# Six operations moved within a six-layer fp32 transformer kernel on one core

## The chip, the core and the metric

The kernel runs on one core of a Trainium2 chip. Its time is the device time of one execution in microseconds (us), the median of three runs. TensorE (PE) does the matrix products, VectorE (DVE), ScalarE (ACT) and GpSimd (POOL) the element-wise work, and SyncE (SP) issues the loads of the weights.

## The reference, cut to what matters

Sequence 256, width 1024, everything in float32. Four layers of attention and gated FFN are followed by a second block: FFN, a mixer, cross attention to a memory, FFN.

```python
for layer in range(4):                       # mixer = layer % 3
    h = rmsnorm(x, attn_norm[layer])
    m = (diff_attention, stick_breaking_attention, sliding_window_attention)[layer % 3](h, ...)
    x = x + m @ w_o[layer]
    h = rmsnorm(x, ffn_norm[layer])
    x = x + conv_gated_ffn(h, w_up, conv_w, conv_b, w_down)   # (silu(gate) * val) @ w_down, F = 2752
x = rmsnorm(x, final_norm)
# second block, each step as x = x + weight * rmsnorm(f(rmsnorm(x)))
f = swiglu(h, w_gate, w_up, w_down)          # F = 2816
y = concat(moba_attention(...), multiscale_pool(...)) @ w_out
c = memory_cross_attention(h, mem_n, wq, wkv, wo)
f = swiglu(...)
```

Layers 0 and 3 are differential: a = p0 - lam * p1, o = rmsnorm(a @ v). Layer 2 is the sliding window one.

## The kernel before, in words

All activations stay in SBUF, as eight chunks of 128 channels by 256 tokens. Weights stream through in blocks of 1 MB (1024 x 256 or 256 x 1024). Each fp32 product is made of three fast matmuls: each operand is split into a rounded high part and the remainder, and `product` (L1083 to L1087) issues hi*hi, hi*lo and lo*hi. For the weights the split is two operations of 128 x 2048: ACT copies `sb_raw` to `sb_w_hi` (`split`, L887) once the block has landed and once PE is done with the block three places earlier; DVE subtracts it from `sb_raw` into `sb_w_lo` (`split`, L1651) once the high part is there. There are three slots for each of `raw`, `w_hi` and `w_lo`; SP starts the load of a block when the low part of the block three places earlier is made (L485).

The engines have their programs written out, each in its own `@block` function, and meet by semaphores only. Within an engine nothing overtakes: what stands first in the text runs first. So the text's order is the order around the change.

A mixer (`mix` of PE, `mix_act`, `mix` of DVE) goes through half blocks h = 0, 1, 2, ...: N blocks of projections, then 4 blocks of the output product with w_o, and two half blocks to a block; in a half block PE makes 8 products (24 matmuls of 256 columns). Between the half blocks stand attention's small steps, at the places of the table `AT` (L61). In differential layers N = 12 and, for each head g: `scores`, then `turn` (transposes of the combined probabilities), then `values`, then `back` (L1380 and L1390: the result, normalised by ACT's `scale_values`, is transposed back to channels). ACT's `out_hi` (L830) and DVE's `out_lo` (L1945) split what `back` left in PSUM. For h below 24 all of them use bank 3, so that `back(g)` waits until `out_lo(g - 1)` has read it. `back` stands at h = 13, 14, 15, 16 for the first four heads. On ACT and DVE a weight split stands at the end of every odd half block: block n + h//2 + 3 at h.

In the sliding layer N = 6. Its output product runs over h = 12 to 19: `out_half(i, half)` makes eight products in a half block, and of its last block all sixteen at h = 19, the first of which wait for chunk 6 and those after the first two for chunk 7. `mix_values` (L1302, L1303) makes the value product of one pair of heads; that of the last pair (g = 7) stands behind the half block h = 17. ACT's `values_hi` (L734) and DVE's `values_lo` (L1886) then make chunk 7 from it.

Between layers stand transitions. A `bridge` joins two norms: the first after layer 3 (norm without a residual, `src` is "x", with two projections of the memory on PE meanwhile), one after the first FFN of the second block, one after the mixer (both with projections meanwhile), and the last after the cross attention, where PE has nothing but 12 matmuls that only keep it busy (`keep_warm`, L1593). Each bridge begins on ACT with `exp_and_ln` (L709), a load of the table set that holds exp and ln; also every root in a mixer and in an FFN does so. FFN steps are `up(s0)` and `down(s0)` of each of the engines, PE going through 11 pairs of 128 channels twice; from s0 = 2 on, the second block's FFNs use wide matmuls of 512 columns that take all four upper banks, so that PE's `up(2)` waits in its middle for DVE to have read `up(1)`'s first result (`take(0)`, L2047, semaphore `u_free`).

## Time and profile before

| | before |
|---|---|
| median of 3 runs | 1767.79 us (1767.72 to 1768.34) |
| the profiled execution | 1768.03 us, span 1766.3 us |
| busy PE / PE weight loads / DVE / ACT / POOL | 99% / 96% / 72% / 58% / 6% |
| granted TensorE clock, mean | 0.999 |
| HBM read | 303.53 MB, mean 172 GB/s |
| a 1 MB block of w_o, of w_qkv, from issue to landing | 4.9 us, 5.4 us |
| ACT table loads | 18, 1.28 us each |

The span is the time between the first and the last instruction; 1.7 us lie around it. PE is busy nearly all the time, and a busy row of PE is one matmul from its start to its modelled end. Matmuls overlap, so the time between two starts tells more than the length of a row. In the timelines a row gives start, length, engine, line of the kernel, operation and tiles, and in brackets how long the engine sat idle before it and what ended that.

### The profile page before, as it was taken

What the parts mean: (1) busy time and instruction counts of PE and PEld (TensorE: products, weight loads), DVE (VectorE), ACT (ScalarE), POOL (GpSimd) and SP (SyncE); (2) the same over time, 40 slices, a digit from 0 to 9 for tenths busy, and PEclk for the clock granted to TensorE, in tenths of its full rate; (3) what the DMA queues carried; (4) which work ended last, traced back from release to release, by engine and by line L of the source; (5) the groups of instructions that cost most, each with busy time, mean ns of one, the idle gap of its engine ahead of it and who ended that gap; (6) DMA issues with size and microseconds to landing.
All of it is one profiled execution on the core that took longest, in us unless ns stands there. A gap on an engine that the chain in (4) does not pass through costs nothing.

```text
span 1766.3 us, 34785 instructions
## 1 busy us (share of the span) xinstructions
PE 1754.9 (99%) x13798; PEld 1688.8 (96%) x13798; DVE 1277.0 (72%) x1859; ACT 1027.7 (58%) x1538; POOL 97.6 (6%) x144
## 2 busy tenths in 40 slices
PE   9999999999999999999999999999999999999998
PEld 8999999999999999999999999999999999998887
DVE  7667868877787886787876687788666776556665
ACT  5776555666555566655566755566444655456444
POOL 3000000122000013000000000002000020000000
PEclk9999999999999999999999999999999999999999
DMA  9445654534565544565554456556555554435652
GB/s 305 148 144 163 198 189 156 189 124 142 170 211 179 184 161 155 168 215 178 169 189 143 144 174 206 181 171 209 171 189 193 164 168 135 165 122 190 196 182 95
DMA packets 238486, 306.32 MB, mean 173 GB/s; under 512 B 13762, under 2 KB 212980, under 8 KB 238332
## 3 DMA queue, kind: packets, MB, share of 16 engines
q1 hardware_dynamic: 236708, 300.27, 52.4%
q0 software_dynamic: 1552, 4.28, 0.7%
q8 instruction: 85, 1.39, 0.3%
q14 instruction: 37, 0.30, 0.1%
q10 hardware_dynamic: 104, 0.07, 0.0%
HBM read 303.53 MB, written 1.07 MB: 172 GB/s over the span
## 4 chain that ended last, share of the span: by engine, by line
PE 93%; DVE 3%; ACT 2%; issue 1%; DMA 1%; DVEq 0%; POOL 0%; ACTq 0%; POOLq 0%
PE ps L1085 26%; PE ps L1086 25%; PE ps L1087 25%; PE ps L1437 7%; PE ps L1439 3%; PE ps L1252 1%; ACT sb_w_hi L887 1%; DVE sb_w_lo L1651 1%; DMA sb_raw<-in_da_w_qkv 1%; PE ps L1272 1%; PE ps L1593 0%; PE ps L1302 0%; PE ps L1289 0%; PE ps L1244 0%; PE ps L1098 0%
## 5 line engine op out<-in xcount | busy, mean ns | idle before, releaser
L1651 DVE TENSOR_TENSOR sb_w_lo<-sb_raw,sb_w_hi 128x2048 fp32r<-128x2048 f32 x283 | 646.6, 2290 | 285.6 <-ACT sb_w_hi L887 285.0
L1085 PE MATMUL ps<-sb_a_hl,sb_w_hi 128*128 128x256 f32 x2608 | 746.9, 286 | 1.5 <-DVE sb_a_hl L1665 0.5
L1086 PE MATMUL ps<-sb_a_hl,sb_w_hi 128*128 128x256 f32 x2608 | 737.7, 283 | 0.0
L1087 PE MATMUL ps<-sb_a_hl,sb_w_lo 128*128 128x256 f32 x2608 | 737.6, 283 | 0.0
L887 ACT ACTIVATE sb_w_hi<-sb_raw 128x2048 fp32r<-128x2048 f32 x283 | 538.5, 1907 | 185.5 <-PE ps L1087 119.4
L1085 PEld LDWEIGHTS ps<-sb_a_hl,sb_w_hi 128*128 128x128 f32 x2608 | 499.6, 192 | 10.1 <-issue 6.5
L1086 PEld LDWEIGHTS ps<-sb_a_hl,sb_w_hi 128*128 128x128 f32 x2608 | 499.8, 192 | 0.4
L1087 PEld LDWEIGHTS ps<-sb_a_hl,sb_w_lo 128*128 128x128 f32 x2608 | 499.7, 192 | 0.0
L1085 PE MATMUL ps<-sb_hh,sb_w_hi 128*128 128x256 f32 x912 | 257.0, 282 | 0.0
L1086 PE MATMUL ps<-sb_hl,sb_w_hi 128*128 128x256 f32 x912 | 256.8, 282 | 0.0
L1087 PE MATMUL ps<-sb_hh,sb_w_lo 128*128 128x256 f32 x912 | 256.6, 281 | 0.0
L1022 ACT ACTIVATE sb_work<-sb_work,sb_cw 128x256 f32<-128x256 f32 (+1 forms) x176 | 96.4, 595 | 148.7 <-DVE sb_work L2047 145.9
L1437 PE MATMUL ps<-sb_a_hl,sb_w_hi 128*128 128x512 f32 x512 | 179.5, 394 | 0.7 <-DVE sb_work L2047 0.7
L1085 PEld LDWEIGHTS ps<-sb_hh,sb_w_hi 128*128 128x128 f32 x912 | 171.8, 188 | 0.5 <-issue 0.2
L1086 PEld LDWEIGHTS ps<-sb_hl,sb_w_hi 128*128 128x128 f32 x912 | 171.8, 188 | 0.0
L1087 PEld LDWEIGHTS ps<-sb_hh,sb_w_lo 128*128 128x128 f32 x912 | 171.6, 188 | 0.0
L2060 DVE SCALAR_TENSOR_TENSOR sb_work<-sb_work,sb_cw 128x255 f32<-128x255 f32 (+3 forms) x352 | 150.6, 480 | 15.4 <-ACT sb_work L1022 14.8
L1439 PE MATMUL ps<-sb_a_hl,sb_w_lo 128*128 128x256 f32 x512 | 143.1, 280 | 0.0
L1437 PEld LDWEIGHTS ps<-sb_a_hl,sb_w_hi 128*128 128x128 f32 x512 | 96.0, 187 | 22.9 <-DVE sb_work L2047 1.0
L1054 ACT ACTIVATE sb_work<-sb_work 128x256 f32<-128x256 f32 (+1 forms) x132 | 53.8, 411 | 100.0 <-DVE sb_work L2060 77.3
L1439 PEld LDWEIGHTS ps<-sb_a_hl,sb_w_lo 128*128 128x128 f32 x512 | 96.6, 189 | 0.3
L1085 PE MATMUL ps<-sb_w_hi,sb_a_hl 128*128 128x256 f32 x304 | 88.7, 292 | 0.0
(261 smaller groups left out, 1819.6 us busy)
## 6 DMA issues: line engine op xcount, KB each, us to landing
sb_raw<-in_ffn_w_up SPq DMA_DIRECT2D x102, 1024.0 KB, 5.4
sb_raw<-in_ffn_w_down SPq DMA_DIRECT2D x66, 1024.0 KB, 5.0
sb_raw<-in_da_w_qkv SPq DMA_DIRECT2D x23, 1024.0 KB, 5.4
sb_raw<-in_ffn_w_gate SPq DMA_DIRECT2D x22, 1024.0 KB, 5.3
sb_raw<-in_w_o SPq DMA_DIRECT2D x16, 1024.0 KB, 4.9
sb_raw<-in_sb_w_qkv SPq DMA_DIRECT2D x12, 1024.0 KB, 5.2
sb_raw<-in_xa_wkv SPq DMA_DIRECT2D x8, 1024.0 KB, 5.7
sb_raw<-in_w_in SPq DMA_DIRECT2D x8, 1024.0 KB, 5.8
```

The lines of the kernel that those rows point to most:

```text
L887: act.activation(w_hi[:, a % RING, :], raw[:, a % RING, :], ACT.Copy).then_inc(hi_ready, 1)
L1022: act.activation(acc[ps, c, h, :], us[ps, c, h, :], ACT.Identity, scale=cw[ps, bass.ds(at + rw + 64 * s, 1)], bias=cw[ps, bass.ds(at + rb ...
L1054: act.activation(sil[ps, c, :], src, ACT.Silu).then_inc(sil_ready, 1)
L1085: pe.matmul(o, hi1, hi2, start=start, stop=False, skip_group_check=True)
L1086: pe.matmul(o, hi1, lo2, start=False, stop=False, skip_group_check=True)
L1087: return pe.matmul(o, lo1, hi2, start=False, stop=stop, skip_group_check=True)
L1252: ins = pe.matmul(PS[:, 4 + s, qb * P:(1 + 2 * qb) * P], qT[s * HD:(s + 1) * HD, g, qb * P:(qb + 1) * P], keys[:, 0:(qb + 1) * P], start=T ...
L1272: ins = pe.transpose(PS[:, 6 + s, n * P:(n + 1) * P], prob[:, g % 4, s, n * P:(n + 1) * P], ident[:, :])
L1437: pe.matmul(o.rearrange("p (e t) -> p e t", e=2), wl[0][:, k, cs], a_hl[a][:, :, k, :], start=k == 0, stop=False, skip_group_check=True)
L1439: return pe.matmul(o[:, T:2 * T], wl[1][:, k, cs], a_hi[a][:, k, :], start=False, stop=k == KC - 1, skip_group_check=True)
L1651: dve.tensor_tensor(w_lo[:, a % RING, :], raw[:, a % RING, :], w_hi[:, a % RING, :].bitcast(F32), ALU.subtract).then_inc(lo_ready, 1)
L2060: dve.scalar_tensor_tensor(out=acc[ps, c, h, sh:T], in0=us[ps, c, h, 0:T - sh], scalar=cw[ps, bass.ds(at + rw + 64 * s, 1)], in1=acc[ps, c ...
```

## The change

It moves six operations, as the table has them, and drops two.

| where | before | after |
|---|---|---|
| differential layers (0 and 3), ACT and DVE | the split of block n+9 at the end of h = 13 | at the end of h = 15, right ahead of the split of block n+10 |
| sliding layer, PE | `mix_values(7)` behind the eight products of h = 17 | behind the first four of them |
| first bridge, ACT | the split of block n+3 behind the first pair of `prep_hi` | behind the second pair |
| last FFN, DVE | `up(1)`: split, then `take(0)` | `take(0)`, then split |
| bridges after the mixer and after the cross attention, ACT | begin with a table load | no table load |

```diff
@@ mix_act and mix of DVE
-                if h % 2 and i < N + 3:
+                late = at["back"][0] if form == "diff" else None
+                if late and h - 2 == late:
+                    split(b + 2)
+                if h % 2 and i < N + 3 and h != late:
                     split(b + 3)
@@ bridge, ACT
-                    exp_and_ln(act)
+                    if ph["before"]["kind"] == "ffn":
+                        exp_and_ln(act)
...
                         prep_hi(ph["then"], i, not ph["blocks"])
-                        if i == 0 and ph["blocks"]:
+                        if i == (0 if ph["src"] == "y" else 1) and ph["blocks"]:
                             split(ph["n"] + 3)
@@ mix of PE
-                def out_half(i, half):
+                def out_half(i, half, first_m=0, last_m=KC):
...
-                        order = [(half, m) for m in range(KC)]
+                        order = [(half, m) for m in range(first_m, last_m)]
...
-                    if half == 1:
+                    if half == 1 and last_m == KC:
                         ins.then_inc(blocks_done, 1)
...
+                    elif form == "slide" and h == at["values"][-1]:
+                        out_half(h // 2 - N, h % 2, last_m=KC // 2)
+                        mix_values(ph["groups"] - 1)
+                        out_half(h // 2 - N, h % 2, first_m=KC // 2)
...
-                            if at["values"][g] == h:
+                            if at["values"][g] == h and (form != "slide" or g < ph["groups"] - 1):
                                 mix_values(g)
@@ mix of DVE
-                    late = at["parts"][::2] if form == "stick" else ()
+                    late = at["parts"][::2] if form == "stick" else at["back"][:1] if form == "diff" else ()
+                    if h - (1 if form == "stick" else 2) in late:
+                        split(b + 2)
                     if h % 2 and i < N + (2 if a == 1 else 3) and h not in late:
                         split(b + 3)
-                    if h - 1 in late:
-                        split(b + 2)
@@ ffn of DVE, up
-                    if not packed(ph, s0):
+                    late_root = s0 == 1 and ph["dst"] == "tok"
+                    if not packed(ph, s0) and not late_root:
                         split(b + 3, s)
...
                     take(0)
+                    if late_root:
+                        split(b + 3)
```

What stands in a row on DVE in layer 0, from the q projection taken at h = 13 to that at h = 17, before and then in the changed kernel (there L1659 is the split, L1840 a take, L1953 `out_lo`):

```order
L1832 TENSOR_TENSOR sb_qT<-ps,sb_r_all 128x512
L1945 SCALAR_TENSOR_TENSOR sb_a_hl<-ps,sb_gains,sb_a_hl 128x256
L1651 TENSOR_TENSOR sb_w_lo<-sb_raw,sb_w_hi 128x2048
L1945 SCALAR_TENSOR_TENSOR sb_a_hl<-ps,sb_gains,sb_a_hl 128x256
L1832 TENSOR_TENSOR sb_kT<-ps,sb_r_all 128x512
L1945 SCALAR_TENSOR_TENSOR sb_a_hl<-ps,sb_gains,sb_a_hl 128x256
L1651 TENSOR_TENSOR sb_w_lo<-sb_raw,sb_w_hi 128x2048
L1945 SCALAR_TENSOR_TENSOR sb_a_hl<-ps,sb_gains,sb_a_hl 128x256
L1832 TENSOR_TENSOR sb_qT<-ps,sb_r_all 128x512
```

```order
L1840 TENSOR_TENSOR sb_qT<-ps,sb_r_all 128x512
L1953 SCALAR_TENSOR_TENSOR sb_a_hl<-ps,sb_gains,sb_a_hl 128x256 x2
L1840 TENSOR_TENSOR sb_kT<-ps,sb_r_all 128x512
L1953 SCALAR_TENSOR_TENSOR sb_a_hl<-ps,sb_gains,sb_a_hl 128x256
L1659 TENSOR_TENSOR sb_w_lo<-sb_raw,sb_w_hi 128x2048 x2
L1953 SCALAR_TENSOR_TENSOR sb_a_hl<-ps,sb_gains,sb_a_hl 128x256
L1840 TENSOR_TENSOR sb_qT<-ps,sb_r_all 128x512
```

The split between `out_lo(0)` and `out_lo(1)` is gone, and two stand together ahead of `out_lo(3)` and the next take.

The same stretch on ACT, from `scale_values(2)` at h = 13 to `out_hi(3)` at h = 16, before and then changed (L890 is its split there):

```order
L812 ACTIVATE sb_work,sb_sub_small<-ps 128x128 x2
L816 ACTIVATE sb_sub_small<-sb_sub_small 128x1 x2
L819 ACTIVATE sb_sub_small<-sb_sub_small 128x2
L824 ACTIVATE sb_work<-ps,sb_sub_small 128x128 x2
L887 ACTIVATE sb_w_hi<-sb_raw 128x2048
L830 ACTIVATE sb_a_hl<-ps,sb_gains 128x256
L812 ACTIVATE sb_work,sb_sub_small<-ps 128x128 x2
L816 ACTIVATE sb_sub_small<-sb_sub_small 128x1 x2
L819 ACTIVATE sb_sub_small<-sb_sub_small 128x2
L824 ACTIVATE sb_work<-ps,sb_sub_small 128x128 x2
L830 ACTIVATE sb_a_hl<-ps,sb_gains 128x256
L887 ACTIVATE sb_w_hi<-sb_raw 128x2048
```

```order
L824 ACTIVATE sb_work<-ps,sb_sub_small 128x128 x2
L830 ACTIVATE sb_a_hl<-ps,sb_gains 128x256
L812 ACTIVATE sb_work,sb_sub_small<-ps 128x128 x2
L816 ACTIVATE sb_sub_small<-sb_sub_small 128x1 x2
L819 ACTIVATE sb_sub_small<-sb_sub_small 128x2
L824 ACTIVATE sb_work<-ps,sb_sub_small 128x128 x2
L830 ACTIVATE sb_a_hl<-ps,sb_gains 128x256
L890 ACTIVATE sb_w_hi<-sb_raw 128x2048 x2
```

`out_hi(1)` now follows `scale_values(2)` directly, and both splits follow `out_hi(2)`.

On DVE in the last FFN, `up(0)` and `up(1)`, before and then changed (L2056 is a take there, L2096 the product of silu and value, L2105 its low part):

```order
L1651 TENSOR_TENSOR sb_w_lo<-sb_raw,sb_w_hi 128x2048
L2085 TENSOR_TENSOR sb_work<-sb_work 128x256 x2
L1651 TENSOR_TENSOR sb_w_lo<-sb_raw,sb_w_hi 128x2048
L2047 TENSOR_TENSOR sb_work<-ps,sb_r_all 128x512
L2094 TENSOR_TENSOR sb_hl<-sb_work,sb_hh 128x256 x2
```

```order
L1659 TENSOR_TENSOR sb_w_lo<-sb_raw,sb_w_hi 128x2048
L2096 TENSOR_TENSOR sb_work<-sb_work 128x256 x2
L2056 TENSOR_TENSOR sb_work<-ps,sb_r_all 128x512
L1659 TENSOR_TENSOR sb_w_lo<-sb_raw,sb_w_hi 128x2048
L2105 TENSOR_TENSOR sb_hl<-sb_work,sb_hh 128x256 x2
```

`take(0)` and the split have changed places.

## Rows read from the trace of the kernel before

**Rows 1.** The page: busy engines, and DVE's score maxima (busy us, mean ns).

```profile
PE 1754.9 (99%) x13798; PEld 1688.8 (96%) x13798; DVE 1277.0 (72%) x1859; ACT 1027.7 (58%) x1538; POOL 97.6 (6%) x144
...
L1854 DVE CUSTOM_DVE_ANT_0 sb_work<-ps,sb_bias 128x128 f32<-128x128 f32 (+1 forms) x80 | 23.8, 354 | 5.7 <-PE ps L1252 5.7
```

**Rows 2.** Waits of PE: who waited for whom, us in total, times, longest.

```profile
PE ps L1390 <- DVE sb_a_hl L1945: 0.9, 2, 0.5
```

**Rows 3.** Timeline of PE, layer 0, h = 14 to 17.

```profile
72.08 0.41 PE L1390 MATMUL ps<-sb_ident,sb_work 128*128 128x128 f32 x2 [0.47 <-DVE sb_a_hl L1945]
...
75.08 0.28 PE L1087 MATMUL ps<-sb_a_hl,sb_w_lo 128*128 128x256 f32 x1
75.20 0.27 PE L1390 MATMUL ps<-sb_ident,sb_work 128*128 128x128 f32 x1
...
78.39 0.93 PE L1252 MATMUL ps<-sb_kT,sb_qT 64*128 64x128 f32 x8
```

**Rows 4.** Timeline of ACT, the same stretch.

```profile
67.31 1.91 ACT L887 ACTIVATE sb_w_hi<-sb_raw 128x2048 fp32r<-128x2048 f32 x1
69.11 0.47 ACT L830 ACTIVATE sb_a_hl<-ps,sb_gains 128x256 fp32r<-128x256 f32 x1
```

**Rows 5.** Timeline of DVE, the same stretch.

```profile
69.25 2.29 DVE L1651 TENSOR_TENSOR sb_w_lo<-sb_raw,sb_w_hi 128x2048 fp32r<-128x2048 f32 x1 [4.25 <-ACT sb_w_hi L887]
71.46 0.48 DVE L1945 SCALAR_TENSOR_TENSOR sb_a_hl<-ps,sb_gains,sb_a_hl 128x256 fp32r<-128x256 f32 x1
...
78.49 0.69 DVE L1832 TENSOR_TENSOR sb_qT<-ps,sb_r_all 128x512 f32<-128x512 f32 x1 [0.97 <-PE ps L1087]
```

**Rows 6.** Timelines of ACT, PE and DVE, sliding layer, h = 16 to 19.

```profile
688.45 0.81 ACT L725 ACTIVATE sb_work<-ps 128x768 f32<-128x768 f32 x1 [0.40 <-PE ps L1272]
...
691.21 0.66 PE L1302 MATMUL ps<-sb_work,sb_v 128*64 128x256 f32 x4
...
692.71 0.28 PE L1087 MATMUL ps<-sb_a_hl,sb_w_lo 128*128 128x256 f32 x1
693.13 0.36 PE L1085 MATMUL ps<-sb_a_hl,sb_w_hi 128*128 128x256 f32 x1
693.33 0.28 PE L1086 MATMUL ps<-sb_a_hl,sb_w_hi 128*128 128x256 f32 x1
...
692.56 0.42 DVE L1886 TENSOR_TENSOR sb_a_hl<-ps,sb_a_hl 128x256 fp32r<-128x256 f32 x1 [3.32 <-ACT sb_a_hl L734]
```

**Rows 7.** Timelines of ACT, DVE and PE, first bridge.

```profile
1196.31 1.90 ACT L887 ACTIVATE sb_w_hi<-sb_raw 128x2048 fp32r<-128x2048 f32 x1
...
1198.64 0.88 DVE L1665 SCALAR_TENSOR_TENSOR sb_a_hl<-sb_x,sb_gains,sb_a_hl 128x256 fp32r<-128x256 f32 x2 [0.80 <-ACT sb_a_hl L934]
1201.82 2.28 DVE L1651 TENSOR_TENSOR sb_w_lo<-sb_raw,sb_w_hi 128x2048 fp32r<-128x2048 f32 x1
...
1204.16 0.39 PE L1085 MATMUL ps<-sb_a_hl,sb_w_hi 128*128 128x256 f32 x1 [0.20 <-DVE sb_w_lo L1651]
```

**Rows 8.** Timelines of ACT, DVE and PE, last bridge.

```profile
1562.40 1.28 ACT L709 ACT_TABLE_LOAD   x1
...
1562.42 2.29 DVE L1651 TENSOR_TENSOR sb_w_lo<-sb_raw,sb_w_hi 128x2048 fp32r<-128x2048 f32 x1 [2.97 <-ACT sb_w_hi L887]
1564.82 0.69 DVE L1720 TENSOR_TENSOR sb_qT<-sb_qT 128x512 f32<-128x512 f32 x1
...
1566.38 1.97 PE L1109 MATMUL ps<-sb_qT,sb_ones 128*128 128x256 f32 x8 [0.25 <-DVE sb_qT L1722]
```

**Rows 9.** Timelines of DVE and PE, last FFN, `up(1)` and `up(2)`.

```profile
1597.89 2.29 DVE L1651 TENSOR_TENSOR sb_w_lo<-sb_raw,sb_w_hi 128x2048 fp32r<-128x2048 f32 x1 [2.29 <-ACT sb_w_hi L887]
1600.10 0.68 DVE L2047 TENSOR_TENSOR sb_work<-ps,sb_r_all 128x512 f32<-128x512 f32 x1
...
1595.43 1.91 PE L1576 MATMUL ps<-sb_ident,sb_x 128*128 128x128 f32 x16
...
1600.84 0.50 PE L1437 MATMUL ps<-sb_a_hl,sb_w_hi 128*128 128x512 f32 x1 [0.72 <-DVE sb_work L2047]
```

## The prediction, made before the changed kernel ran

> **What bounds the kernel.** I read the page first. PE is busy 1754.9 us of the span, DVE 72%, ACT 58% [rows 1]. So PE is the bound, and a move of work on another engine can only pay where PE waits for it. The second view is PE's waits: who let it go, and how often. They are few and short; the two for L1945, 0.9 us in all, are `back(2)` in the two differential layers [rows 2]. The third is PE's timeline around each wait, and the fourth is that of ACT and DVE at the same place, to see what stood ahead of the late operation.
>
> One thing must be put right before the waits are added. A matmul row is 0.28 us long, but the next starts 0.12 us after it (75.08 to 75.20) [rows 3]. A printed idle time counts from the modelled end of the last row, so the stall, start to start, is the idle time plus 0.16 us. At 72.08 it is 0.47 + 0.16 = 0.63 us. The Trainium skill, Perfetto Trace Analysis, section "Identifying the Most-Contended Engine", says that PE's busy share is a poor measure of its nearness to the peak, since pipelined instructions look smaller in the trace. By that rule the overlap is to be counted as I do; by the printed idle alone each stall would be 0.16 us smaller. The steps of 0.12 us bear the rule out here.
>
> After some stalls the first matmul is also slower to hand over: 693.13 to 693.33 is 0.20 us and not 0.12, so 0.08 us more [rows 6].
>
> **Differential layers, twice.** `back(2)` starts at 72.08, let go by `out_lo(1)` [rows 3], which ran 71.46 to 71.94 and stood right behind DVE's split of 69.25 to 71.54 [rows 5]. ACT's `out_hi(1)` at 69.11 stood behind ACT's split of 67.31 [rows 4]. The change takes both splits out of the way. `back(1)` ends near 68.1, so `out_hi(1)` ends near 68.6 and `out_lo(1)` near 69.1, over 2 us before PE wants it at 72.08 - 0.63 = 71.45. The stall goes: 0.63 us in each of two layers, 1.26 us.
>
> What is late next? At h = 15 ACT now has `out_hi(2)` until 72.4 and then two splits of 1.91, to 74.3 and 76.1. DVE follows with two of 2.29, to 76.6 and 78.9, and only then come `out_lo(3)` (0.48) and the take (0.69, before at 78.49) [rows 5]: until 80.0. The maxima, 4 x 0.30 us from the page (23.8 us over 80) [rows 1], end at 81.2. Four dates of PE stand against this, all 0.63 us earlier than before:
> - h = 18 wants the low part of block n+9. The scores of h = 17 start at 77.8 and last 0.93 [rows 3], so this is about 78.6; it is there at 76.6. Margin 2.0 us.
> - the scores of h = 18 come 24 x 0.12 + 0.93 = 3.8 us after those of h = 17, at 81.6, and want the maxima of 81.2. Margin 0.4 us, the thinnest.
> - h = 20 wants block n+10 near 86; it is there at 78.9.
> - `back(3)` at 74.6 wants `out_lo(2)`, made at about 72.9.
>
> SP is shifted too: the load of block n+12 starts with the low part of n+9, at 76.6 instead of 71.5, and that of n+13 at 78.9 instead of 77.1. With 4.9 us a block, and both sharing the engines, they are there by about 86.5. ACT cannot split n+12 before PE ends h = 19, near 85.5, so at worst ACT starts 1 us late, on a block that PE wants at h = 24, near 101. I count nothing for it. Bounds of the two layers: -0.3 us (a late maximum takes 0.8 in each) to +1.4 us (the hand over too).
>
> **Sliding layer.** PE waits for chunk 7 at 693.13. The matmul before started at 692.71, so it is 0.42 us where 0.12 is the step: 0.30, and 0.08 for the hand over, 0.38 us. DVE made the chunk from 692.56 to 692.98 [rows 6]. Now four products (12 x 0.12 = 1.44 us) follow the value product, so the chunk comes 1.44 us earlier. The value product itself needs ACT's copy of the transposed probabilities, and that is the possible new wait: the copy ends at 688.45 + 0.81 = 689.26, and PE comes at 691.21 - 1.44 = 689.77 [rows 6]. It fits by 0.5 us. Gain 0.38, bounds 0 and 0.38.
>
> **First bridge.** At 1204.16 PE waits for the low part of block n+3: 0.20 + 0.16 = 0.36, with the hand over 0.44 us. DVE made it from 1201.82 on, and had lost 0.80 us before 1198.64 waiting for ACT's second pair, which stood behind the split of 1196.31 to 1198.21 [rows 7]. With the second pair ahead of the split, it ends near 1197.1, and DVE takes it at 1197.8 without a wait. The third pair then comes from ACT at 1199.0 to 1199.8, which costs DVE perhaps 0.1 us. So the split on DVE begins about 0.7 us earlier, at 1201.1, and ends at 1203.4; PE wants it at 1203.8. Gain 0.44, bounds 0.1 and 0.44.
>
> **Last bridge.** ACT's table load, 1.28 us at 1562.40, goes. The square sum that releases PE at 1566.38 began with DVE's L1720 at 1564.82, and DVE's split ended only at 1562.42 + 2.29 = 1564.71 [rows 8]. So the load was hardly the last thing: 0.11 us. PE still stalls there, for 0.41 - 0.11 = 0.30 us. The Trainium skill, ScalarE: Activation LUTs, section "What ACT_TABLE_LOAD costs", gives about 2.66 us for a switch to another set, a load of 1.28 and a drain. By that the sum would not change, since the split on DVE stands behind it either way; the row has 1.28 us and the next work follows without such a drain. The other dropped load, at the bridge after the mixer, lies beside PE's memory products, and PE has no wait there: nothing. Without that cover it would cost its 1.28 us. Bounds of both: 0 and 0.41 us.
>
> **Last FFN.** PE stalls at 1600.84 for 0.72 + 0.16 = 0.88 us, with the hand over 0.96, until `take(0)`, which ran behind a split that itself waited 2.29 us for ACT [rows 9]. PE's `up(1)` ended at 1595.4; the half that `take(0)` reads was done 8 products, 2.9 us, before. DVE was free from 1597.89 - 2.29 = 1595.60 on. So `take(0)` now runs 1595.6 to 1596.3, within the time in which DVE was idle, and the split starts at 1597.89 as before. PE wants the take at 1600.84 - 0.88 = 1599.96. Nothing is later. Gain 0.96, bounds 0.88 and 0.96.
>
> **Sum.** 1.26 + 0.38 + 0.44 + 0.11 + 0.96 = 3.15 us. The profiled execution took 1768.03 us, so this gives 1764.88; it stood 0.24 above the median of 1767.79, and as a median the forecast is 1767.79 - 3.15 = 1764.64 us, 0.18% less. A measurement of this kernel tells about 0.2%, 3.54 us, from no change: 1764.25 and 1771.33 are the borders. The bounds of all terms together are 0.7 and 3.6 us.
>
> **Rivals.**
> - *Some waits move instead of going.* Against the gain speaks the 0.4 us between the maxima and the scores in both differential layers, and the 0.4 us of the first bridge. If DVE is 0.7 us later than I reckon in the layers, each loses 0.3; if the bridge's split is still the last, 0.3 there; if the copy in the sliding layer is late, 0.3 more. The gain falls by 1.2 to 1.9 us: 1766.1 us. For it speaks that two of the margins, 0.4 us each, are sums of five and more durations with none of the waits for a semaphore in between counted; against it that every duration in them has its row and that a first loss sets in only beyond the margin.
> - *Slower: a starved block in the differential layers.* The place is h = 18, where PE needs block n+9. If ACT's first late split is held back behind something, both splits being one after the other, its pair of 1.91 + 2.29 = 4.2 us is late; PE has 2.0 us of margin and would stall 2.2 us in each layer, 4.4 us against the 3.15 gained: 1769.0 us. It decides from a delay of 2.0 us on, and costs more than all gains from 3.6 us on. Against it: this block stood in its slot already at 67.31, where it was split before, and ACT has nothing else to do [rows 4].
> - *More than the sum.* The last bridge gives all of its 0.41 us instead of 0.11, the differential layers 0.08 more each for the hand over, and other stalls are 0.1 us longer than their rows let me read: 3.7 us, 1764.1 us.
> - *No effect.* The moved pieces were not what PE waited for; the releasers are inferred. 1767.8 us. The rows of DVE directly before each stall speak against it.
>
> **Chances.** The forecast 0.62, with its own range of 1764.1 to 1765.2; waits that move 0.20; more than the sum 0.10; no effect 0.04; slower than before 0.04. Of the forecast's own range the lower tail, some 0.17, lies below 1764.25, as does nearly all of the third rival, 0.09: faster by over 0.2% 0.26. Slower by over 0.2% needs the starved block at more than its price, 0.03. Within 0.2%: 0.71. For 8 in 10, the range goes from 1763.8, where only the far end of the third rival is left out, to 1766.8, which takes in the moved waits.
>
> **What would show it.** In the profile after: no wait of L1390's counterpart for `out_lo` in either differential layer, and no new one before the scores of h = 18; a step of 0.12 us instead of 0.42 between the first and second chunk of the sliding layer's last block; no wait for a low half at the first bridge; 16 table loads; the last bridge's wait still there, a bit shorter; none in `up(2)` of the last FFN. PE's busy time stays, the span goes to about 1763.2 us. If the scores of h = 18 wait for the maxima, or if block n+9 is waited for, my reckoning of the queue on DVE is wrong. If the waits are gone and the time has not fallen by about their sum, the counting of start to start is wrong.

## The result, and the profile after

The changed kernel takes 1764.48 us (median of 20 executions, 1763.84 to 1765.18), the kernel before 1767.91 (20 executions, 1767.48 to 1768.69). The ratio is 0.998, 95% interval 0.9974 to 0.9987. The forecast was 1764.6 us, 0.12 above; the fall of the medians is 3.43 us where 3.15 was forecast. By its interval the gain is 0.13 to 0.26%, so it lies on the border that the prediction drew at 0.2%.

The profiled execution took 1764.83 us with a span of 1763.1, against 1768.03 and 1766.3: 3.20 us less. The page of the kernel after, its busy times:

```profile
PE 1752.9 (99%) x13798; PEld 1687.8 (96%) x13798; DVE 1276.5 (72%) x1859; ACT 1025.4 (58%) x1536; POOL 98.0 (6%) x144
```

ACT has two instructions fewer, the two table loads. The waits of PE after (who waited for whom: us in total, times, longest):

```profile
PE ps L1601 <- POOL sb_ones L614: 1.8, 1, 1.8
PE ps L1089 <- DVE sb_a_hl L1673: 1.0, 1, 1.0
PE ps L1256 <- DVE sb_sm_small L1862: 0.8, 1, 0.8
PE ps L1089 <- issue: 0.4, 1, 0.4
PE ps L1089 <- DVE sb_w_lo L1659: 0.2, 1, 0.2
```

The wait of `back(2)` [rows 2] is gone, and so are that of the last FFN [rows 9] and one of two for a low half [rows 7]. What is left in this list lies before 40 us, in the start-up. There two waits are longer than before (1.0 and 0.8 us where the kernel before has 0.5 and 0.4). I do not put this down to the change: the programs are the same there, and the other runs show these waits at several lengths. The wait at the last bridge is too short for the list, but it is still there; between these two starts lie 0.42 us where 0.12 is the step, a stall of 0.30 us:

```profile
1563.78 0.28 PE L1091 MATMUL ps<-sb_a_hl,sb_w_lo 128*128 128x256 f32 x1
1564.20 1.97 PE L1113 MATMUL ps<-sb_qT,sb_ones 128*128 128x256 f32 x8
```

The best view for so small a change is not a list of waits. Both kernels have the same 13798 matmuls, so the n-th of one can be set against the n-th of the other, and the difference of their starts followed along the program. Between the places of the table it stays the same to 0.01 or 0.03 us, and it jumps where a wait is gone:

| place (time before) | forecast | step in the trace of after |
|---|---|---|
| start-up, to 60 us | 0 | +0.04 |
| `back(2)`, layer 0, 72.08 | -0.63 | -0.63 |
| sliding layer, 693.13 | -0.38 | -0.30, -0.07 |
| `back(2)`, layer 3, 941.5 | -0.63 | -0.63 |
| first bridge, 1204.16 | -0.44 | -0.36, -0.10 |
| last bridge, 1566.38 | -0.11 | -0.11 |
| last FFN, 1600.84 | -0.96 | -0.88, -0.10 |
| sum (of the unrounded steps) | -3.15 | -3.16 |

Without the start-up the sum is -3.20. Where two numbers stand, the first is the stall, the second the slower hand over of the matmul behind it.

The timelines of PE, ACT and DVE after, layer 0, h = 14 to 17 (start, us, engine, line, tiles; in brackets the idle time before, and what ended it), which answer to [rows 3 to 5]:

```profile
71.49 0.38 PE L1394 MATMUL ps<-sb_ident,sb_work 128*128 128x128 f32 x2
...
78.62 0.38 PE L1089 MATMUL ps<-sb_a_hl,sb_w_hi 128*128 128x256 f32 x1
...
81.69 0.93 PE L1256 MATMUL ps<-sb_kT,sb_qT 64*128 64x128 f32 x8
...
71.91 0.47 ACT L830 ACTIVATE sb_a_hl<-ps,sb_gains 128x256 fp32r<-128x256 f32 x1 [1.06 <-PE ps L1394]
72.28 3.71 ACT L890 ACTIVATE sb_w_hi<-sb_raw 128x2048 fp32r<-128x2048 f32 x2
...
68.66 0.48 DVE L1953 SCALAR_TENSOR_TENSOR sb_a_hl<-ps,sb_gains,sb_a_hl 128x256 fp32r<-128x256 f32 x1 [3.62 <-ACT sb_a_hl L830]
...
74.22 4.50 DVE L1659 TENSOR_TENSOR sb_w_lo<-sb_raw,sb_w_hi 128x2048 fp32r<-128x2048 f32 x2 [1.31 <-ACT sb_w_hi L890]
...
80.38 0.42 DVE L1862 CUSTOM_DVE_ANT_0 sb_work<-ps,sb_bias 128x256 f32<-128x256 f32 x1
```

`back(2)` at 71.49 waits for nothing: `out_lo(1)` was done at 69.14. The two splits stand together behind `out_hi(2)`. The first of the pair on DVE ends at 76.5, PE wants it at 78.62; the maxima end at 80.80, and the scores that want them come at 81.69.

### The profile page after: what moved, and what is told of

It is laid out like the page before. It is cut to its first block, busy times and chain, and to the rows that moved or that the text cites. A ratio compares the mean times of both kernels' runs of the same rounds, so it can differ in the third digit from the quotient of the medians.

```text
span 1763.1 us, 34784 instructions
## 1 busy us (share of the span) xinstructions
PE 1752.9 (99%) x13798; PEld 1687.8 (96%) x13798; DVE 1276.5 (72%) x1859; ACT 1025.4 (58%) x1536; POOL 98.0 (6%) x144
## 4 chain that ended last, share of the span: by engine, by line
PE 98%; DVE 1%; ACT 1%; DMA 1%; issue 0%; DVEq 0%; POOL 0%; POOLq 0%; ACTq 0%
PE ps L1089 27%; PE ps L1090 27%; PE ps L1091 27%; PE ps L1445 7%; PE ps L1447 3%; PE ps L1256 1%; DMA sb_raw<-in_da_w_qkv 1%; PE ps L1276 1%; PE ps L1601 0%; PE ps L1306 0%; PE ps L1248 0%; PE ps L1293 0%; PE ps L1102 0%; PE ps L1373 0%; PE ps L1331 0%
## 5 line engine op out<-in xcount | busy, mean ns | idle before, releaser
L1659 DVE TENSOR_TENSOR sb_w_lo<-sb_raw,sb_w_hi 128x2048 fp32r<-128x2048 f32 x283 | 646.3, 2290 | 277.3 <-ACT sb_w_hi L890 276.7
L890 ACT ACTIVATE sb_w_hi<-sb_raw 128x2048 fp32r<-128x2048 f32 x283 | 538.3, 1907 | 184.6 <-PE ps L1091 118.6
```

Of the source, the lines that this page charges most:

```text
L890: act.activation(w_hi[:, a % RING, :], raw[:, a % RING, :], ACT.Copy).then_inc(hi_ready, 1)
L1659: dve.tensor_tensor(w_lo[:, a % RING, :], raw[:, a % RING, :], w_hi[:, a % RING, :].bitcast(F32), ALU.subtract).then_inc(lo_ready, 1)
```

## The experiments

Twelve runs. The first four put one part of the change each on the kernel before; the others start from the kernel after. A time is the median of 10 executions where nothing else is said, with that of the kernel before on the same chip; beside it stands the step of PE's matmuls at the place in question, in the one profiled execution of the run. The readings rest on these steps: each of the first four medians is lower than that of the kernel before, but the interval of each ratio takes in 1 (the widest gain has 0.9983 to 1.0002). Of each edit the lines that matter are shown; `+` lines are the experiment's.

### One part at a time

**The late splits of the differential layers alone**, on ACT and in the same way on DVE.

```
+ late = at["back"][0] if form == "diff" else None
+ if late and h - 2 == late:
+     split(b + 2)
+ if h % 2 and i < N + 3 and h != late:
      split(b + 3)
```

> Only the late splits of block n+9 in the two differential layers are put on the kernel before. My theory: the two stalls at `back(2)` are 0.63 us each, start to start, and nothing else moves: 1.26 us less than before, of which 0.63 in each layer, in the trace to within 0.05. Rival (waits move: the maxima are late for the scores of h = 18): only 0.3 to 0.4 in each layer, with a new wait of the scores. Rival (the printed idle is the whole stall): 0.47 in each, 0.94 together.

Measured: 1766.40 us against 1767.84. The steps are -0.632 and -0.631 us, and there is no other from 40 to 1600 us. Together 1.263 us: the sum counted start to start holds, the printed idle alone (0.94) does not. No wait of the scores took the place.

**The last FFN's split alone.**

```
+ late_root = s0 == 1 and ph["dst"] == "tok"
+ if not packed(ph, s0) and not late_root: split(b + 3, s)
...
  take(0)
+ if late_root: split(b + 3)
```

> Only the last FFN's split on DVE is put behind take(0) of its second tile. My theory: the stall of 0.88 us and the slower hand over behind it go, 0.96 to 1.0 us less than before, and the rest of the program keeps its times. Rival (the split, begun later, is what up(2) or the tile after it waits for next): at most 0.3 us less, with a new wait for a low half in that FFN.

Measured: 1766.72 us against 1767.84. The steps are -0.884 and -0.104, 0.99 us, with no new wait in that FFN. But this execution shows a step of +0.13 and +0.07 us at 698.2, in a bridge that the edit does not touch. It comes back below.

**The sliding layer's value product and the first bridge's split.** The edits are those of `mix` and of the bridge in the diff, unchanged.

> Two parts on the kernel before: the sliding layer's last value product inside the half block, and at the first bridge ACT's split behind its second pair. My theory: 0.38 in the sliding layer and 0.44 to 0.46 at the bridge, 0.83 us together, each at its own place in the trace. Rival (waits move: the copy of the transposed probabilities is late for the value product, or DVE's split at the bridge is still the last): 0.1 to 0.4 us together, with a wait of PE for the copy, or one for the low half of n+3.

Measured: 1767.25 us against 1767.84. Sliding layer -0.301 and -0.074, first bridge -0.356 and -0.102: 0.83 us, as forecast. Yet the profiled execution took as long as that of the kernel before: at 698.2 PE lost 0.69 and 0.075 us. POOL and DVE of this run, at the end of the sliding layer:

```profile
693.12 2.00 POOL L623 TENSOR_SCALAR_AFFINE_SELECT sb_bias<-sb_bias 128x2048 f32<-128x2048 f32 x1 [10.45 <-DMA sb_bias<-bias_dram]
...
694.21 3.06 DVE L1655 TENSOR_TENSOR sb_w_lo<-sb_raw,sb_w_hi 128x2048 fp32r<-128x2048 f32 x1
...
698.41 0.36 PE L1085 MATMUL ps<-sb_a_hl,sb_w_hi 128*128 128x256 f32 x1 [0.53 <-DVE sb_a_hl L1669]
```

The split takes 3.06 us and not 2.28, and it begins while POOL masks the bias table.

**The two table loads alone.**

```
- exp_and_ln(act)
+ if ph["before"]["kind"] == "ffn": exp_and_ln(act)
```

> Only the two table loads of ACT are left out (the bridge after the mixer, and the last bridge). My theory: DVE's split at the last bridge ends 0.11 us before the point at which the square sum now begins, so the stall there falls by 0.11 us, and the bridge after the mixer gives nothing: 0.1 us less. Rival (the load stands on the path with its whole 1.28 us, in one place or in both): 1.3 or 2.6 us less. Rival (nothing waits for the load at all): 0.0.

Measured: 1767.59 us against 1767.84. The step at the last bridge is -0.111 us; the bridge behind the mixer shows none. Together the four runs give 1.263 + 0.988 + 0.833 + 0.111 = 3.20 us, and the steps of the whole change, the start-up left out, give 3.20 us too. At these places the parts do not act on one another.

### The margins of the prediction

**The split one half block on instead of two** (h = 14).

```
- if late and h - 2 == late:
+ if late and h - 1 == late:
      split(b + 2)
```

On DVE likewise.

> On the kernel after: in the differential layers the first late split (block n+9) is done at h = 14 and not at h = 15, between `out_hi(1)` and `out_hi(2)`. My theory (what matters is that the split is neither ahead of out(1) nor of out(2)): ACT starts it at about 71.0, DVE has it until about 75.2, and `out_lo(2)` behind it ends near 75.6, where PE wants it at 74.6 for `back(3)`: a stall of 0.8 to 1.1 us in each layer, about 2 us later than the kernel after, the same as before or a bit slower. Rival (DVE's split fits in before out(2), since the block is long there): no stall, the time of after. Rival (only the stall's place moves, its size stays): 0.63 in each, 1.3 us later than after.

Measured: 1767.81 us against 1767.85, as slow as before the change. DVE and PE, layer 0:

```profile
72.61 2.29 DVE L1659 TENSOR_TENSOR sb_w_lo<-sb_raw,sb_w_hi 128x2048 fp32r<-128x2048 f32 x1 [3.54 <-ACT sb_w_hi L890]
74.82 0.68 DVE L1840 TENSOR_TENSOR sb_kT<-ps,sb_r_all 128x512 f32<-128x512 f32 x1
75.42 0.48 DVE L1953 SCALAR_TENSOR_TENSOR sb_a_hl<-ps,sb_gains,sb_a_hl 128x256 fp32r<-128x256 f32 x1
...
76.05 0.41 PE L1394 MATMUL ps<-sb_ident,sb_work 128*128 128x128 f32 x2 [1.37 <-DVE sb_a_hl L1953]
```

The stall went to `back(3)` and is 1.37 + 0.16 = 1.53 us in each layer, not 0.8 to 1.1. The split ended at 74.90, 0.3 us earlier than I had put it, but I had left out that the `take` of kT (0.68 us) also stands between it and `out_lo(2)`, which so ended at 75.90 and not near 75.6; and PE started 0.15 us behind that end. The mechanism is the forecast one, the queue was read one row short.

**Both splits at h = 17**, four half blocks on for block n+9 and two for n+10: the slower rival made real. On DVE, and in the same way on ACT, in place of the two at h = 15:

```
+ if form == "diff" and h - 4 in late:
+     split(b + 1)
+     split(b + 2)
```

> On the kernel after: in the differential layers the splits of n+9 and n+10 both stand at h = 17, to put the slower rival of the prediction to the test (a starved block at h = 18). DVE then starts the split of n+9 behind the maxima, near 80.2, and ends it at 82.5; PE wants the block at 78.6. My theory: a stall of 3.9 us in each of the two layers, 7.8 us later than after, 4.6 later than before: 1772.3. Rival (PE only needs the low part for every third product and gains by going on with the rest): less than 2 us in each. Rival (margin larger than reckoned): 0.

Measured: 1776.05 us against 1767.85 (4 executions; ratio 1.0045, interval 1.0028 to 1.0062), 11.6 above the kernel after and not 7.8. PE in layer 0, and stretches of its trace in both layers (bounds, length, busy time of PE and the others; the granted clock stands in the third column from the right):

```profile
82.40 0.58 PE L1090 MATMUL ps<-sb_a_hl,sb_w_hi 128*128 128x256 f32 x1 [3.62 <-DVE sb_w_lo L1660]
82.78 0.42 PE L1091 MATMUL ps<-sb_a_hl,sb_w_hi 128*128 128x256 f32 x1
82.99 0.41 PE L1092 MATMUL ps<-sb_a_hl,sb_w_lo 128*128 128x256 f32 x1
83.21 0.41 PE L1090 MATMUL ps<-sb_a_hl,sb_w_hi 128*128 128x256 f32 x1
...
70.00:78.50 8.50, 8.50 (x75) 8.24 (x73) 2.19 (x4) 4.76 (x8) 0.00 (x0) 1.00 0.01 2
78.50:82.40 3.90, 0.28 (x5) 0.00 (x1) 3.62 (x11) 3.90 (x9) 0.00 (x0) 0.79 0.00 0
82.40:88.00 5.60, 5.60 (x28) 5.45 (x30) 4.35 (x2) 0.52 (x3) 0.00 (x0) 0.54 0.78 290
88.00:94.00 6.00, 6.00 (x53) 5.67 (x52) 3.98 (x17) 3.87 (x10) 0.00 (x0) 1.00 0.70 253
...
952.00:956.70 4.70, 1.20 (x12) 0.66 (x10) 4.20 (x11) 4.70 (x9) 0.00 (x0) 1.00 0.00 0
956.70:962.00 5.30, 5.30 (x32) 4.79 (x32) 4.29 (x2) 0.58 (x3) 0.00 (x0) 0.68 0.79 291
```

The stall itself is the forecast one, 3.69 us against 3.9 (layer 3: 3.58). But behind it in layer 0 the matmuls start every 0.21 us and not every 0.12; the mean granted clock from 82.4 to 88.0 is 0.54, so PE ran mostly at the lower level of 1.2 GHz. That costs 2.3 us more. In layer 3 the clock was still 1.00 through the stall and 0.68 over the 5.3 us behind it, which costs 1.5 us more. So the slower rival was real in its mechanism, and its price must include the clock: a stall of 3.6 or 3.7 us costs 5 to 6. After the stalls of 1.53 us in the run before the steps stayed at 0.12.

**The value product behind two products instead of four** (`first_m` of the second call likewise).

```
- out_half(h // 2 - N, h % 2, last_m=KC // 2)
+ out_half(h // 2 - N, h % 2, last_m=KC // 4)
```

> On the kernel after: the last value product of the sliding layer stands behind two products of the half block, not four, so PE comes to it 0.72 us earlier (6 x 0.12 us). The prediction said that the copy of the transposed probabilities fits by 0.5 us. My theory: the copy ends at 688.65 in the kernel after, PE comes at 689.16 - 0.72 = 688.44, so PE waits 0.2 to 0.3 us for ACT, and as nothing is gained behind it the time is 0.2 to 0.4 us later than after, with one new wait of the value product for ACT. Rival (the copy is ready far earlier than the rows read, or the margin isn't one): no wait, no difference.

Measured: 1764.73 us against 1767.85. ACT and PE:

```profile
687.75 0.81 ACT L725 ACTIVATE sb_work<-ps 128x768 f32<-128x768 f32 x1 [0.40 <-PE ps L1276]
...
688.62 0.66 PE L1306 MATMUL ps<-sb_work,sb_v 128*64 128x256 f32 x4 [0.19 <-ACT sb_work L725]
```

PE now waits for the copy, and by the steps the block ends 0.23 us later than in the kernel after. In the kernel after the product starts at 689.16 with the copy done at 687.84 + 0.81 = 688.65: the margin of 0.5 us is a margin. The median is 0.25 us above that of the kernel after. The profiled execution also lost 1.11 + 0.07 us at the bridge behind this layer, again beside the select.

**DVE's split out of the last bridge's way, and then the load back.** DVE's split of block n+1 goes behind the two square sums instead of ahead of them: it stands in the bridge, behind the second sum, and no longer in the mixer.

```
+ split(ph["n"] + 1)
```

> On the kernel after: DVE's last split of the cross mixer is moved behind the two square sums of the last bridge, so that it no longer lies ahead of them. The prediction left 0.30 us of stall at the last bridge, put down to DVE's split. Theory A (the prediction's: the split alone holds the sums back): the stall of 0.30 us goes, 0.3 us less than after. Theory B (read since from the trace of after: ACT's third square waits 0.84 us for PE itself, ends at 1563.26, and the second sum starts 0.10 behind it): nothing changes, to within 0.05 us. In both the split comes later and must not be waited for.

Measured: 1764.62 us; PE's step at the last bridge against the kernel after is under 0.02 us. The prediction's remainder of 0.30 us is right in size, but theory B is right on its cause. ACT, then DVE of this run:

```profile
1561.24 0.60 ACT L904 ACTIVATE sb_qT<-ps 128x512 f32<-128x512 f32 x1 [0.42 <-PE ps L1091]
1562.68 0.60 ACT L904 ACTIVATE sb_qT<-ps 128x512 f32<-128x512 f32 x1 [0.84 <-PE ps L1091]
...
1563.38 0.69 DVE L1730 TENSOR_TENSOR sb_qT<-sb_qT 128x512 f32<-128x512 f32 x1 [0.82 <-ACT sb_qT L904]
```

DVE waits 0.82 us for the third square, and that one waits 0.84 us for PE's own product. What remains of this stall is not won by moving DVE's split. On top of that edit, the table loads go back:

```
- if ph["before"]["kind"] == "ffn": exp_and_ln(act)
+ exp_and_ln(act)
```

> As the run before, with ACT's two table loads put back: at the last bridge neither DVE's split nor anything else hides the load ahead of the squares. By the row of 1.28 us and no drain: the load goes from about 1560.3 to 1561.6, the first two squares end at 1562.7, the sums are 0.15 to 0.25 us later than in the kernel after, and so is PE: 0.2 us. By the Trainium skill, ScalarE: Activation LUTs, section 'What ACT_TABLE_LOAD costs', about 2.66 us for a switch: the first square would start 1.4 us later still and PE would be 1.5 us later. Rival (a load is worth its 1.28 us wherever it stands): 1.3 us later.

Measured: 1764.71 us; PE's step is +0.110 us against the kernel after, so 0.11 was lost and not 0.15 to 0.25. ACT and PE of this run:

```profile
1560.39 1.28 ACT L709 ACT_TABLE_LOAD   x1
1561.69 1.63 ACT L904 ACTIVATE sb_qT<-ps 128x512 f32<-128x512 f32 x3
...
1564.37 1.97 PE L1112 MATMUL ps<-sb_qT,sb_ones 128*128 128x256 f32 x8 [0.25 <-DVE sb_qT L1729]
```

The first square starts 1.30 us after the load does: no drain stands between them. The Trainium skill, ScalarE: Activation LUTs, section "What ACT_TABLE_LOAD costs", states about 2.66 us for every switch to a different set; an estimate by it puts the square near 1563.05. It does not come out here, but this load is no switch: the set is one that ACT already holds, as the kernel after does without the load. A real switch of the same trace is that to the table of silu in layer 0's FFN, ahead of which ACT was busy up to 145.07:

```profile
145.09 1.28 ACT L1057 ACT_TABLE_LOAD   x1
146.38 0.42 ACT L1057 ACTIVATE sb_work<-sb_work 128x256 f32<-128x256 f32 x1
```

There too the next operation starts 1.29 us after the load, so in this kernel a switch costs ACT 1.3 us. At the last bridge the load of 1.28 us costs PE 0.11 even where no split hides it, since ACT has 0.42 and 0.84 us of waiting for PE between its squares, in which it catches up. The prediction had put 1.28 us on a load without cover.

### The select behind the sliding layer

Four profiled executions had lost time at a bridge that no edit had touched (two of the first group of runs, two of the second), always where POOL's masking of the bias table (one select, 2.0 us) lay beside DVE's split. Its start is set by the arrival of the table, 9.7 to 12.3 us after POOL issued the load. Two runs put it by hand, with a wait of POOL ahead of the select.

```
+ pool.wait_ge(hi_ready, ph["n"] + 4)
```

> On the kernel after: POOL's masking of the bias table behind the sliding layer (one select, 2.0 us) is made to wait for ACT's split of the same bridge, so that it begins together with DVE's split. Seen in the runs so far: where the select lies beside DVE's split for 0.35 us the split takes 2.50 instead of 2.28, and beside it for 0.91 us, 3.06, and PE waits 0.69 us. My theory (DVE's split stands still while POOL's select runs, but for 0.13 us): the split takes 2.28 + 2.0 - 0.13 = 4.15 us, and PE's stall at that bridge is 1.8 us, with the hand over 1.9 us: the kernel is 1.9 us later than after. Rival (the longer split in those runs was a disturbance of memory traffic and not of POOL): 2.3 to 2.5 us for the split, no stall.

Measured: 1764.26 us against 1767.85. The wait that I had chosen was of a later block, so the select began at 705.38, in the FFN, and this run does not test what was expected of it; there it lay beside the next two splits. DVE:

```profile
693.72 2.28 DVE L1660 TENSOR_TENSOR sb_w_lo<-sb_raw,sb_w_hi 128x2048 fp32r<-128x2048 f32 x1
...
703.21 6.33 DVE L1660 TENSOR_TENSOR sb_w_lo<-sb_raw,sb_w_hi 128x2048 fp32r<-128x2048 f32 x2
```

The pair takes 6.33 us where the kernel after has 4.49: 1.84 us more for a select of 2.0. PE does not wait for them, and the bridge's split is at its 2.28.

```
+ pool.wait_ge(hi_ready, ph["n"] + 2)
```

> On the kernel after: as in the run before, but POOL's select waits for ACT's split of the block at 691.7, which is the one that DVE splits behind the sliding layer (the run before had waited for a block two later: its select began at 705.38, beside the next two splits of DVE, which together took 6.33 us instead of 4.49, without a wait of PE). My theory (DVE stands still beside the select): DVE's split at 693.7 takes 4.1 to 4.2 us instead of 2.28, PE stalls at that bridge for 1.7 to 1.8 us and hands over 0.07 slower: 1.8 us later than after. Rival (memory traffic made it long): 2.3 to 2.6 us, no stall of over 0.3.

Measured: 1765.49 us against 1767.95, 1.0 above the kernel after; PE's steps at the bridge are 1.06 and 0.07 us. POOL, DVE and PE:

```profile
693.98 4.01 POOL L623 TENSOR_SCALAR_AFFINE_SELECT sb_bias<-sb_bias 128x2048 f32<-128x2048 f32 x1 [11.67 <-ACT sb_w_hi L891]
...
693.84 2.28 DVE L1660 TENSOR_TENSOR sb_w_lo<-sb_raw,sb_w_hi 128x2048 fp32r<-128x2048 f32 x1
696.04 0.69 DVE L2015 TENSOR_TENSOR sb_x<-ps,sb_x 128x512 f32<-128x512 f32 x1
696.64 1.63 DVE L1674 SCALAR_TENSOR_TENSOR sb_a_hl<-sb_x,sb_gains,sb_a_hl 128x256 fp32r<-128x256 f32 x1
...
698.41 0.36 PE L1090 MATMUL ps<-sb_a_hl,sb_w_hi 128*128 128x256 f32 x1 [0.90 <-DVE sb_a_hl L1674]
```

My number (4.15 us for the split) was wrong, and so was the form of the theory; the rival, memory traffic, falls too. The select came 0.14 us behind the split, and this time the select is the long one: 4.01 us where it takes 2.00 alone. The split keeps its 2.28. The next DVE instruction, L2015, reads one operand from PSUM and is not held at all (0.69). The one behind it, L1674, whose operands all lie in SBUF, takes 1.63 us instead of 0.48; it ends at 698.27, 0.28 us after the select. So the hold goes by turns: who starts first goes through, the other stands. This is what the Trainium skill says (SBUF — State Buffer, section "Who interferes with whom"): the pair of ports that DVE and GpSimd share goes to the first for its whole instruction, and a `tensor_tensor` with both inputs in SBUF takes part in it against a GpSimd operation that reads SBUF. The rows agree with each of these points. In all four executions in which the select came first, the split is longer by the overlap less 0.13 to 0.14 us: 0.22 for 0.35, 0.27 for 0.41, 0.78 for 0.91, 1.20 for 1.34.

This bears on the change. The sliding layer's edit brings the split nearer to the select. POOL issues the load of the table at 681.61 (681.02 after), and a select of 2.0 us that begins more than 694.73 - 2.0 - 681.61 = 11.12 us later still runs when DVE's split starts; after the change that bound is 693.75 - 2.0 - 681.02 = 10.73. The select waits for the table, not for PE, so where it is late the split begins earlier only to stand still, and up to the 0.38 us of the sliding layer are given back. Of eleven profiled executions in which the select was left where it is, four show a loss: 0.20, 0.26, 0.77 and 1.18 us. The first of them has the sliding layer unchanged. The second (h = 14, above) had its select 11.15 us after the load; by the two bounds, an estimate, the old place would have had an overlap of 0.03 us there, under the 0.13 that cost nothing. The other two, 11.66 and 12.33 us after it, would have lost at the old place too, but less. How often the loss comes, eleven executions do not tell.

**Both out of the way.** The select waits as in the first of these runs, and DVE's lambda factors of layer 0 (seven small instructions, 2.0 us in all) go behind the first maxima, with ACT's part of them.

```
- if h == 4 and ph["n"] == 0: lambdas()
+ if h == 5 and ph["n"] == 0: lambdas()
+ pool.wait_ge(hi_ready, ph["n"] + 4)
```

> On the kernel after, two more operations placed elsewhere: POOL's select behind the sliding layer waits for ACT's split of block n+3 of the FFN (so it never lies beside the split of the bridge, from which PE waited 0.2 to 1.2 us in three of nine profiled executions), and DVE's lambda factors of layer 0 (nine small instructions, 2.0 us) are made at h = 5, behind the first maxima, instead of at h = 4. My theory: no wait of PE for the maxima at 38.1 us (0.91 us start to start in the profile of after, 0.5 to 0.6 in others, none where the start-up was slower), none at 697: a median 0.3 to 0.8 us below that of after, about 1763.9, and all executions nearer to each other. Rival (the lambda factors only move the wait to the next maxima or to a split): the median of after to within 0.1. A new wait before 45 us in layer 0 would speak for the rival.

(At that point it was four of nine executions, not three, and the instructions are seven.) Measured: 1764.16 us (11 executions, 1763.86 to 1764.60) against 1767.95; ratio 0.9979, interval 0.9970 to 0.9988. It is 0.32 below the median of the kernel after, and its executions lie within 0.74 us where those of after spread over 1.34. The intervals of the two ratios overlap; of all pairs of an execution of each, it is the faster in 79%. So it beats the kernel before clearly and the kernel after by about 0.3 us, at the low end of what I expected; the two were not timed beside each other (the kernel before took 1767.95 beside the one, 1767.91 beside the other). Which of the two moves gives it is not told apart: the run with the select alone in the FFN already has 1764.26. No wait of PE for the maxima is left in this execution, nor one at the bridge, and none came up before 45 us. Its waits of PE:

```profile
PE ps L1602 <- POOL sb_ones L614: 1.7, 1, 1.7
PE ps L1090 <- DVE sb_a_hl L1674: 0.5, 1, 0.5
PE ps L1090 <- issue: 0.4, 1, 0.4
PE ps L1090 <- DVE sb_w_lo L1660: 0.2, 1, 0.2
```

## Why the prediction was right, and where it was not

- **Start to start.** The rule that a stall is the printed idle time plus 0.16 us carried the whole sum. The first run tells it from the printed idle (1.263 against 0.94 us). With the slower hand over the terms came out within 0.03 us of the trace. The 0.16 us rest on the rows: the section of Perfetto Trace Analysis in the Trainium skill that the prediction names speaks of PE's busy share as a measure of nearness to the peak, and a row of 0.28 us at a step of 0.12 [rows 3] is where the correction comes from.
- **Differential layers.** 0.63 in each, as forecast. DVE's two splits ended at 78.7 where I had 78.9, the maxima at 80.80 where I had 81.2; the thinnest margin was 0.9 us and not 0.4, since DVE's rows overlap by some 0.09 us each (78.63 + 0.48 is 79.11, and the take starts at 79.02) and I had added them whole. The upper bound of 1.4, with 0.08 us of hand over gained in each, did not come: behind the stall only 0.03 us more were won.
- **Sliding layer.** 0.38 forecast, 0.375 measured, and the margin against the copy was real. What I had not seen is the select of POOL behind it. Nothing in the prediction looks at POOL there, although it stood in the trace of before from 692.29 to 694.29, 0.44 us ahead of DVE's split. In an execution where the table is late, the term is given back in part or whole.
- **First bridge.** 0.46. DVE's split ended at 1199.40 + 2.28 = 1201.68, PE starts on it at 1202.18: the margin is 0.5, where 0.4 was forecast.
- **Last bridge.** The size, 0.11 with 0.30 left, was right. The reason for what is left was wrong: I put it down to DVE's split, and it is the third square, which waits for PE. The 0.11 was luck too: the prediction took it as the distance from the split's end (1564.71) to the sum (1564.82), but with the split out of the way the load cost the same 0.11 us, so it was not the split that kept the gain small.
- **Last FFN.** 0.99. `take(0)` ran before the split, and PE came at 1597.78 without a wait, 0.117 us after the start before it. The take began at 1593.34, which is the forecast 1595.6 less the 2.2 us won up to there. The hand over was 0.10 and not 0.08. DVE and PE after:

```profile
1593.34 0.69 DVE L2056 TENSOR_TENSOR sb_work<-ps,sb_r_all 128x512 f32<-128x512 f32 x1
1595.71 2.29 DVE L1659 TENSOR_TENSOR sb_w_lo<-sb_raw,sb_w_hi 128x2048 fp32r<-128x2048 f32 x1 [1.69 <-ACT sb_w_hi L890]
...
1597.78 0.39 PE L1445 MATMUL ps<-sb_a_hl,sb_w_hi 128*128 128x512 f32 x1
```

- **Slower rival.** It did not come. The starved block, made real at 3.7 us, was dearer than its stall because the clock fell. At the 2.2 us that the prediction priced this was not tried; at 1.5 the clock held, at 3.6 and 3.7 it fell.
- **What stays open.** The medians fell by 3.43 us, the traces by 3.20. One difference between them may be in the last FFN: in the three profiled experiments that leave it as before (the late splits, the sliding layer with the bridge, the loads) PE loses 0.19 to 0.35 us there against the profiled execution of before, from 1600 us on, in steps of 0.01 us; none of the ten with the new order does. I did not try what makes it. The spread of the executions, 1.2 and 1.3 us, is wide enough to hold the 0.23 us as well: the profiled executions lie 0.12 and 0.35 us above their medians, and that is the difference.

## What to carry to other kernels

Where one engine is busy 99% of the span, add its stalls start to start, one by one, and ask of each what stood ahead of the late instruction in its own queue; such terms add up, and here four parts tried alone gave the whole to 0.01 us. When a piece is moved two half blocks, test the places between and beyond: one half block less gave a stall 0.9 us longer than the old one, both splits at h = 17 gave one of 3.7 us. And before a margin is called safe, look at every engine that touches the same stretch, GpSimd too, whose start may hang on a transfer that differs by 2.6 us from one execution to the next.

## What the runs showed of the hardware that I had not expected

- A held instruction shows no idle time in the profile: its row is only longer (3.06 for 2.28 us, or 4.01 for 2.00), so no view of waits names the hold. It is found by comparing durations of one form.
- After a stall of 3.7 us the granted clock was 0.54 over 5.6 us (matmuls every 0.21 us), which added 2.3 us; after one of 3.58 us it was 0.68 over 5.3 us and added 1.5.
- The first 60 us differ although the program there is the same in all runs but one (the one that moves the lambda factors): against the profile of before PE stands there at -0.47 to +0.16 us in twelve of the other thirteen, and at +0.84 in one in which PE had its first loaded tile (`in_attn_norm`) 0.69 us later. I take the waits at 15.3 and 38.1 us, which are of different length in each, to absorb a part of it; that was not tested.
